# Summing the states of three one-way token tiles: 512-column TensorE products with two weightings, or one 256-column product each and additions on VectorE

**Profile.** How to read it: one execution, slowest core, us unless ns; L and a number is a source line. 1 busy time by engine, 2 the same in 40 slices (tenths; PEclk the granted TensorE clock), 3 DMA queues, 4 the chain that set the end, 5 groups by cost and what they waited for, 6 DMA issues and landing times.

```text
span 1027.7 us, 13079 instructions; the slowest of 8 cores (1000.6 to 1027.7 us)
## 1 busy us (share of the span) xinstructions
PE 938.1 (91%) x4988; PEld 771.1 (75%) x4988; DVE 676.2 (66%) x692; ACT 488.8 (48%) x799; POOL 406.7 (40%) x471
## 2 busy tenths in 40 slices
PE   5968989899899999998999999878899878979997
PEld 1368878687787887977978878467888767867886
DVE  1396955682663644728617636686767668988996
ACT  1443663332330431423313304566777768757884
POOL 0143326646356346365454562873444430000000
PEclk9989999999788888898888888999999999998999
DMA  8911302121020020111201200307344379999994
GB/s 262 327 48 58 96 21 84 38 70 37 20 83 20 23 81 20 62 41 42 82 4 38 82 1 1 106 1 244 124 146 143 104 199 318 335 323 317 339 324 177
DMA packets 34814, 124.45 MB, mean 121 GB/s; under 512 B 5440, under 2 KB 5568, under 8 KB 33472
## 3 DMA queue, kind: packets, MB, share of 16 engines
q1 hardware_dynamic: 32304, 119.61, 36.4%
q10 hardware_dynamic: 2448, 4.00, 1.3%
HBM read 123.07 MB, written 0.52 MB: 120 GB/s over the span
## 4 chain that ended last, share of the span: by engine, by line
PE 58%; DVE 14%; POOL 12%; DMA 6%; issue 5%; ACT 5%; SPq 0%; POOLq 0%; DVEq 0%; ACTq 0%
PE ps_ssd L587 25%; PE ps_e L1966 10%; POOL srL L1153 3%; PE ps_ssd L655 3%; PE ps_ssd L641 3%; POOL srH L1153 3%; DVE wt L111 2%; PE ps_a L1424 2%; PE ps_a L1381 2%; DVE hT L305 2%; PE ps_a L1436 2%; PE ps_ssd L609 2%; POOL xw L1133 2%; DMA xt<-in_ctx 2%; POOL wsL L111 2%
## 5 line engine op out<-in xcount | busy, mean ns | idle before, releaser
L587 PE MATMUL ps_ssd<-hTH,wsH 128*128 128x512 f32 (+1 forms) x576 | 223.6, 388 | 0.0
L587 PE MATMUL ps_ssd<-hTL,wsH 128*128 128x512 f32 (+1 forms) x576 | 215.9, 375 | 0.0
L587 PE MATMUL ps_ssd<-hTH,wsL 128*128 128x512 f32 (+1 forms) x576 | 215.9, 375 | 0.0
L998 DVE TENSOR_SCALAR cv<-pre,conv 128x1280 f32<-128x1280 f32 x24 | 65.3, 2722 | 195.9 <-POOL pre L1115 195.8
L1000 DVE SCALAR_TENSOR_TENSOR cv<-pre,conv,cv 128x1280 f32<-128x1280 f32 x96 | 173.5, 1807 | 3.4
L587 PEld LDWEIGHTS ps_ssd<-hTH,wsH 128*128 128x128 f32 x576 | 119.3, 207 | 17.5 <-issue 1.9
L587 PEld LDWEIGHTS ps_ssd<-hTH,wsL 128*128 128x128 f32 x576 | 119.0, 207 | 17.5 <-issue 1.9
L587 PEld LDWEIGHTS ps_ssd<-hTL,wsH 128*128 128x128 f32 x576 | 118.7, 206 | 16.3
L111 POOL TENSOR_TENSOR wsL<-raw_s,wsH 128x1024 fp32r<-128x1024 f32 x41 | 103.6, 2535 | 50.6 <-ACT wsH L740 50.6
L1133 POOL TENSOR_TENSOR xw<-tk,W 128x256 f32<-128x256 f32 x112 | 70.4, 658 | 65.0 <-PE ps_ssd L655 65.0
L769 ACT ACTIVATE cv<-cv 128x1280 f32<-128x1280 f32 x24 | 30.5, 1273 | 137.0 <-DVE cv L1000 137.0
(11 more groups left out here) (281 smaller groups left out, 1926.7 us busy)
## 6 DMA issues: line engine op xcount, KB each, us to landing
tail_raw<-in_w_tail SPq DMA_DIRECT2D x58, 512.0 KB, 10.8
raw_more<-in_w_tail SPq DMA_DIRECT2D x48, 512.0 KB, 12.4
raw_s<-in_w_front SPq DMA_DIRECT2D x44, 512.0 KB, 3.5
late<-in_w_late SPq DMA_DIRECT2D x32, 512.0 KB, 4.8
wm<-in_w_mod SPq DMA_DIRECT2D x8, 1024.0 KB, 10.2
xt<-in_x SPq DMA_DIRECT2D x8, 512.0 KB, 12.3
wc<-in_w_c SPq DMA_DIRECT2D x8, 512.0 KB, 5.5
raw_more<-in_w_tail ACTq DMA_DIRECT2D x6, 512.0 KB, 6.6
```

Source lines behind the costliest of these rows:

```text
L587: ins = pe.matmul(o[:, 0:width], wp[a][:, kk], h[b][:, kk, tok:tok + width], start=kk == 0 and (a, b) == PARTS[0], stop=kk == KD - 1 and ( ...
L998: step(dve.tensor_scalar(out, tap_at(0), cw[:, 0:1], cw[:, TAPS:TAPS + 1], ALU.mult, ALU.add))
```

**Starting point.**

- time, median of 2 runs: 1049.78 us (1044.28 to 1055.28)
- the profiled execution, its own time and span: 1029.53 us, 1027.7 us
- span of cores 0 to 7: 1000.6, 1008.0, 1023.4, 1023.0, 1027.7, 1023.0, 1009.0, 1016.2 us
- granted TensorE clock of cores 0 to 7: 0.973, 0.973, 0.943, 0.939, 0.918, 0.921, 0.945, 0.945
- busy, core 4: PE 91%, weight loads 75%, DVE 66%, ACT 48%, POOL 40%
- chain that ended last: PE 58%, DVE 14%, POOL 12%, DMA 6%, issue 5%, ACT 5%

**Reference program.**

```
for d in (forward, backward):            # backward: tokens flipped
    states[c] = einsum('bcjgn,bcjgrp->bcgrpn', bc, dtx * to_end)     # one per 128-token chunk c
    hs        = hs * chunk_decay[c] + states[c]                      # scan over the chunks
    y_off     = einsum('bcign,bcgrpn->bcigrp', cc, h_before) * exp(a_cum)
y = y_forward + flip(y_backward) + (d_skip[0] + d_skip[1]) * xs
```

**Patch.** Tiles 7, 8 and 9 (`ONE_WAY`) get one product of 256 columns each in PSUM regions of their own (bank 3, both halves, and half of bank 7). At start VectorE adds the two halves of `W` for these tiles, so that the one weighting that GpSimd makes is the right one for either direction. ScalarE copies bank 6 to `H` after the six other tiles; then VectorE adds each of the three products to both halves of `H`, times the core's 0 or 1. `h_ok` is now signalled by VectorE, and `own_decays` waits for it in groups 0 to 6, as it writes bank 7.

```diff
+ONE_WAY = tuple(t for t in STATE_TILES if t > BACK_ONLY[-1])
+BOTH_WAYS = len(STATE_TILES) - len(ONE_WAY)
...
+        def one_way(t):
+            j = ONE_WAY.index(t)
+            return ps[:, 7, 0:GC] if j == 2 else ps[:, 3, j * GC:(j + 1) * GC]
...   # TensorE, state(g)
-                    lo = GC if t in BACK_ONLY else 0
-                    pe.matmul(ps[:, 6, lo:2 * GC], tk[:, t, GC:], xw[:, ... % XW_RING, lo:],
-                              start=n == 0, stop=n == len(STATE_TILES) - 1).then_inc(st_mm, 1)
+                    x = xw[:, (len(STATE_TILES) * g + n) % XW_RING]
+                    if t in ONE_WAY:
+                        if t == ONE_WAY[0]:
+                            pe.wait_ge(z_ev, g + 1)
+                            if g >= 1:
+                                pe.wait_ge(cbm_ok, g)
+                        if t == ONE_WAY[2]:
+                            if g == GROUPS - 1:
+                                pe.wait_ge(e_ok, g + 1)
+                            elif g >= 1:
+                                pe.wait_ge(y_read, g)
+                        pe.matmul(one_way(t), tk[:, t, GC:], x[:, GC:], start=True, stop=True).then_inc(st_mm, 1)
+                    else:
+                        lo = GC if t in BACK_ONLY else 0
+                        pe.matmul(ps[:, 6, lo:2 * GC], tk[:, t, GC:], x[:, lo:], start=n == 0, stop=n == BOTH_WAYS - 1).then_inc(st_mm, 1)
 
             def own_decays(g):
                 pe.wait_ge(sr_ok, g + 1)
                 if g >= 1:
                     pe.wait_ge(y_read, g)
+                if g < GROUPS - 1:
+                    pe.wait_ge(h_ok, g + 1)
...   # own_states(g)
+                pe.wait_ge(h_ok, g + 1)
                 pe.matmul(ps[:, 3, GC:GC + P], cv[...], cvC[:], start=True, stop=True).then_inc(cb_mm, 1)
-                pe.wait_ge(h_ok, g + 1)
...   # ScalarE
             def state_out(g):
-                act.wait_ge(st_mm, len(STATE_TILES) * (g + 1))
+                act.wait_ge(st_mm, len(STATE_TILES) * g + BOTH_WAYS)
                 if g >= 1:
                     act.wait_ge(yo_mm, g)
-                act.activation(H[:], ps[:, 6], ACT.Copy).then_inc(h_ok, 1)
+                act.activation(H[:], ps[:, 6], ACT.Copy).then_inc(h_read, 1)
...   # VectorE, tables_last and a new function
+                turns = slice(ONE_WAY[0], ONE_WAY[-1] + 1)
+                dve.tensor_tensor(W[:, turns, 1], W[:, turns, 1], W[:, turns, 0], ALU.add).then_inc(tab_ok, 1)
...
+            def states_summed(g):
+                dve.wait_ge(st_mm, len(STATE_TILES) * (g + 1))
+                dve.wait_ge(h_read, g + 1)
+                for t in ONE_WAY:
+                    for d in range(2):
+                        cols = slice(d * GC, (d + 1) * GC)
+                        ins = dve.scalar_tensor_tensor(H[:, cols], one_way(t), scan[:, 2 * t + d:2 * t + d + 1], H[:, cols], ALU.mult, ALU.add)
+                    if t != ONE_WAY[-1]:
+                        step(ins)
+                ins.then_inc(h_ok, 1)
...
             for g in range(GROUPS):
                 convolve(g, 0)
                 if g >= 1:
+                    states_summed(g - 1)
                     own_masked(g - 1)
...   # GpSimd, weighted(g)
-                    d0 = 1 if t in BACK_ONLY else 0
+                    d0 = 1 if t in BACK_ONLY + ONE_WAY else 0
...   # VectorE, the last group, behind the group loop
+            mixer.states_summed(g)
             mixer.own_masked(g)
```

More of the change, by code:

```diff
@@ L456, in ssd @@
         halo_ok, conv_ok, xb_ok = sem("halo_ok"), sem("conv_ok"), sem("xb_ok")
-        xw_ok, st_mm, xd_ok, dtx_ok, sr_ok, h_ok = (sem(n) for n in ("xw_ok", "st_mm", "xd_ok", "dtx_ok", "sr_ok", "h_ok"))
+        xw_ok, st_mm, h_read, xd_ok, dtx_ok, sr_ok, h_ok = (sem(n) for n in ("xw_ok", "st_mm", "h_read", "xd_ok", "dtx_ok", "sr_ok", "h_ok"))
         seg_mm, e_ok, cb_mm, cbm_ok, ec_ok = (sem(n) for n in ("seg_mm", "e_ok", "cb_mm", "cbm_ok", "ec_ok"))
@@ L653, in state @@
                     pe.wait_ge(xw_ok, len(STATE_TILES) * g + n + 1)
-                    lo = GC if t in BACK_ONLY else 0
-                    pe.matmul(ps[:, 6, lo:2 * GC], tk[:, t, GC:], xw[:, (len(STATE_TILES) * g + n) % XW_RING, lo:],
-                              start=n == 0, stop=n == len(STATE_TILES) - 1).then_inc(st_mm, 1)
+                    x = xw[:, (len(STATE_TILES) * g + n) % XW_RING]
[13 more added lines that the diff above has]
+                        pe.matmul(ps[:, 6, lo:2 * GC], tk[:, t, GC:], x[:, lo:], start=n == 0, stop=n == BOTH_WAYS - 1).then_inc(st_mm, 1)
             def own_decays(g):
@@ L980, in tables_last @@
                 step(dve.tensor_tensor(flat, flat, m, ALU.mult))
-                dve.tensor_tensor(per_head(flat, 2 * NT), per_head(flat, 2 * NT), bcast(scan.unsqueeze(2), 2 * NT, SH), ALU.mult).then_inc(tab_ok, 1)
+                step(dve.tensor_tensor(per_head(flat, 2 * NT), per_head(flat, 2 * NT), bcast(scan.unsqueeze(2), 2 * NT, SH), ALU.mult))
+                turns = slice(ONE_WAY[0], ONE_WAY[-1] + 1)
+                dve.tensor_tensor(W[:, turns, 1], W[:, turns, 1], W[:, turns, 0], ALU.add).then_inc(tab_ok, 1)
             def convolve(g, ct):
@@ L1093, in _ @@
                     own_scaled(g - 1)
-            last.own_masked, last.own_coefficients, last.own_gated, last.own_scaled = own_masked, own_coefficients, own_gated, own_scaled
+            last.states_summed, last.own_masked, last.own_coefficients, last.own_gated, last.own_scaled = states_summed, own_masked, own_coefficients, own_gated, own_scaled
         @block.gpsimd
```

**Effect.** Slower: a run takes 2.9% more time than it did.

| | before | with the change |
|---|---|---|
| median of all runs | 1049.22 us (1021.43 to 1079.01, 26 runs) | 1072.67 us (1050.15 to 1096.13, 27 runs) |
| profiled execution, its time and span | 1029.53 us, 1027.7 us | 1058.96 us, 1057.2 us |
| granted TensorE clock, cores 0 to 7 | 0.918 to 0.973 | 0.915 to 0.927 |

The ratio to the kernel before is 1.029, 95% interval 1.020 to 1.038: the kernel got slower, by 21 to 40 us with 95% confidence; the lower end is just about 2%. (The ratios leave disturbed runs out; the medians don't.)

The account below looks back on a forecast made before the run. TensorE was taken to bound the group loop, apart from its wait for GpSimd before own_decays. 22 us for seven later starts, less 1.6 us in the last group, gave some 20 us, to 1070; less 2 us for clock, 1068 us (1048 to 1080).

Parts of the forecast that it names:

- TensorE bounds the loop, and the shorter products lie where it waits anyway.: Group loop: TensorE nearly always busy; 1.6 us a group off three products only lengthens its 1.48 us wait before own_decays.
- GpSimd's single weighting brings the first convolution and srL forward by 0.6 us.: GpSimd's last weighting drops from two instructions (1.18 us) to one; halos, srH, srL and VectorE's first convolution come 0.6 us sooner.
- own_decays starts 3.2 us later.: Seven groups: own_decays waits for h_ok at 337.7, behind convolution and six additions (2.5 us), instead of starting at 334.53; 22 us.
- The new idle time gives 2 us back as a higher granted clock.: TensorE, below full clock on most cores: a little new idle time may return as higher granted clock; 2 us taken off.
- The last group gives 1.6 us back.: Last group, outside the loop: its three shortened float32 products save 1.6 us, leaving some 20 us of loss.
- The rival, that the throttle returns most of the idle time: TensorE's clock: most idle time returns as clock, only removed work counts, 1045 us; no own chance (within 2%: 0.55).

**Why the prediction was right.**

Main cause, shown: own_decays, the next work of TensorE, got a new condition, the sum of the states, which VectorE computes behind a 12 us convolution. TensorE now stands idle 8.06 us a group instead of 3.31 (6.52 instead of 1.48 where the granted clock is 0.81). With the six additions moved ahead of that convolution, and everything else of the change kept, the time fell to 1.0007 (0.9987 to 1.0028) of the kernel before, from 1.029 (1.020 to 1.038) with the change as it is. The two ratios were taken apart, each against the kernel before run beside it; but the groups show the same: a group of core 0 at full clock took 66.4 us before, 71.0 with the change and 66.6 with the additions ahead.

TensorE multiplies the state in two batches of products, the second for the last five tiles. In the table, the wait for own_decays lies in the first column.

| core 0, us a group | first product of the second batch to own_decays | own_decays to the first streaming product, mean |
|---|---|---|
| before | 15.26 | 4.37 |
| before, plus the wait for the convolution | 16.71 | 4.80 |
| the change (five groups at full clock) | 18.74 | 5.19 |
| the change, additions ahead of the convolution | 14.70 | 5.12 |
| the change, 24 dummy products in the idle time | 18.75 | 3.32 |

Point by point:

- *TensorE bounds the loop, and the shorter products lie where it waits anyway.* Right, though the wait of 1.48 us that it read is that of the groups at a granted clock of 0.81; in 44 of the 56 groups of the eight cores it was 3.31 us. The part of a group outside these two columns is 46.8 us in both kernels; the 256 columns taken from three products (0.54 us each at 0.81) appear nowhere but as a longer wait.
- *GpSimd's single weighting brings the first convolution and srL forward by 0.6 us.* Right: with the additions out of the way own_decays starts at 14.70 instead of 15.26 us.
- *own_decays starts 3.2 us later.* Mechanism right, size a little low: 3.48 us (18.74 - 15.26). The six additions took 2.69 us, not 2.5, and another 0.14 us lies between their end and own_decays. Two parts of it can be read from the runs: the order behind the convolution, 16.71 - 15.26 = 1.45 us with that wait alone, and then the additions less GpSimd's gain, 18.74 - 16.71 = 2.03 us (2.69 - 0.56 is 2.1). Seven groups make 24.4 us, where 22 were forecast.
- *The new idle time gives 2 us back as a higher granted clock.* This is the step that failed; it has the wrong sign. Where the idle time stands the clock falls: in the group at 273 us the granted clock behind the 8.06 us is 0.50 (1.2 GHz) for all 5.5 us up to the streams. Before, it fell in some groups only; two of the seven of core 0 show hardly a loss (3.50 us, 1.00 in the group at 263 us). On core 0 it costs 5.19 - 4.37 = 0.8 us a group in the mean; over all eight cores this stretch went from 4.34 to 5.07 us, 0.7 us a group or some 5 us in all. In the groups at 0.81 the step is plainest: 3.65 to 3.67 us in all 12 before, 4.58 to 5.54 us in all 20 with the change. With 24 more products in the idle time, and no other edit, the stretch fell to 3.32 us in the mean on core 0 (4.30 on core 1, 3.75 over all cores), and the ratio to the kernel before, run beside it, was 1.021 (1.018 to 1.024). How much of the total the clock makes rests on these rows, since the ratios' intervals are too wide for it. The loss isn't in proportion to the idle time: with the additions ahead of the convolution TensorE was idle 4.02 us, and the stretch took 5.08 us over all cores, as much as behind 8.06 us. There the 0.56 us a group by which own_decays started earlier about made up for it. The Trainium skill, page "TensorE: Matmul & The Clock Gate", section "Part 1: The HAM clock gate (the "warmup" mystery)", says that the array runs at 1.2 GHz after idleness and at 2.4 GHz once kept busy; by that, the trace agrees.
- *The last group gives 1.6 us back.* It did not. From the last own_decays to the end of core 0's span it is 1000.6 - 626.60 = 374.0 us before and 1048.4 - 671.50 = 376.9 us with the change (374.6 with the additions ahead of the group loop's convolution, 374.0 with the dummy products). TensorE waits there for the sum, where it had no such wait before (core 0 with the change):

```profile
695.97 0.77 PE L694 MATMUL ps_ssd<-cvC,cv 128*128 128x128 f32 x2 [6.43 <-DVE H L1034]
```

The two terms that the rows show, 24.4 us and 5 to 6 us for the clock, make 30 us, 2.9% of 1049 us, and match the measured ratio of 1.029. The forecast summed to 18 us: 2 us too little for the later start, 2 us gained where 5 to 6 were lost, and 1.6 us given back that never came. It gave its larger chance, 0.55, to a change within 2%. That 1068 us lies so close to the measured median (1072.67) is in part luck: the medians differ by 23 us, while the ratio of 1.029 stands for 30.

The rival, that the throttle returns most of the idle time, fell: groups grew alike at either granted clock, from 71.26 to 75.65 us at 0.81 (core 5 of both kernels), and from a mean of 66.4 to 71.0 us at full clock (core 0). Nor did 0.81 become rarer: 12 of 56 groups in the profiled execution before, 20 of 56 with the change. What stays open is how often a chip grants 0.81: it differed from core to core and run to run, and goes with much of the spread of the times. The same page and section of the Trainium skill tells of a limit that takes a whole die to 13/16 of the clock under dense load and holds it there; the level, 0.81, agrees with the rows. That a whole die holds it doesn't, and the rows decide: in the kernel before cores 4 and 5 ran at 0.81 in four of seven groups, cores 6 and 7 of the same die in two others.

**What to carry to other kernels.**

When work moves to another engine, ask first where in that engine's order its result will come, and who waits for it: here 2.7 us of additions made TensorE start 3.5 us later in each group behind a long operation, and no later than before ahead of it, where VectorE was idle. A saving on an engine ahead of a wait of its own is worth nothing until that wait is shorter. And look at what follows an idle time of TensorE: it may run at half the clock. Here that cost about as much behind 4 us as behind 8 us, and nothing behind 0.2 or 1.5 us (groups at a granted clock of 0.81).

**What the runs showed of the hardware.**

The same instructions, from own_decays to the first streaming product, by the idle time ahead of them (all eight cores, groups 0 to 6, one execution of each kernel):

| idle time, us | kernel | granted clock of the group | groups | us, mean (lowest to highest) |
|---|---|---|---|---|
| 3.31 | before | full | 44 | 4.53 (3.49 to 5.57) |
| 4.02 | additions ahead of the convolution | full | 56 | 5.08 (4.33 to 5.57) |
| 4.75 | before, plus the wait for the convolution | full | 56 | 4.77 (4.19 to 5.55) |
| 8.06 | the change | full | 36 | 5.07 (4.19 to 5.55) |
| 2.60 | dummy products, first chip | full | 56 | 3.75 (2.87 to 4.55) |
| 1.48 | before | 0.81 | 12 | 3.66 (3.65 to 3.67) |
| 6.52 | the change | 0.81 | 20 | 5.06 (4.58 to 5.54) |
| 0.2 | dummy products, second chip | 0.81 | 14 | 3.41 (3.41 to 3.42) |

Idle time as short as 2.6 us was followed by slow products on one core and by fast ones on another, in the same kernel.

The first operation of a convolution (TENSOR_SCALAR, 128x1280) took 1.04, 2.04 or 2.99 us, and what set it was GpSimd's subtraction of 128x1024 (2.4 us): the operation ended 0.7 us after the subtraction did. Two convolutions of one group with the change, core 0, VectorE and then GpSimd:

```profile
258.65 2.99 DVE L1021 TENSOR_SCALAR cv<-pre,conv 128x1280 f32<-128x1280 f32 x1 [16.88 <-POOL pre L1150]
261.68 8.95 DVE L1023 SCALAR_TENSOR_TENSOR cv<-pre,conv,cv 128x1280 f32<-128x1280 f32 x4
...
276.23 1.04 DVE L1021 TENSOR_SCALAR cv<-pre,conv 128x1280 f32<-128x1280 f32 x1
277.30 6.31 DVE L1023 SCALAR_TENSOR_TENSOR cv<-pre,conv,cv 128x1280 f32<-128x1280 f32 x4
```

```profile
258.56 2.40 POOL L113 TENSOR_TENSOR wsL<-raw_s,wsH 128x1024 fp32r<-128x1024 f32 x1
...
274.22 2.36 POOL L113 TENSOR_TENSOR wsL<-raw_s,wsH 128x1024 fp32r<-128x1024 f32 x1
```

261.64 - 260.96 = 0.68 us, and 277.27 - 276.58 = 0.69 us. It was 0.67 to 0.70 us in all 60 places of core 0 where the two met (20 each before, with the change and with the additions ahead); with no subtraction beside it the operation took 0.94 to 0.95 us. The other four operations took 8.95 us beside GpSimd's srH and srL and 6.31 us with GpSimd idle from 276.58 us on.

That accounts for how little the additions ahead of the convolution delayed it: begun 0.4 us later against the state products than before, its first operation took 2.04 us and ended 0.6 us earlier, as the subtraction did. The Trainium skill, page "GPSIMD Engine Reference", section "1. Specifications", says that GpSimd's access to SBUF is shared with VectorE and contended by some kinds of VectorE instruction; these rows agree with it.
